# Gate and conv input products in whole banks, the sample's columns through the shift's row products, and a new order of the middle

## The diff under test

The conv input product takes the 1024 prompt columns as two groups of 512, in two banks. The 8 sample columns go beside the shift vector into the strip products that project the shift, and come out by the same transposing product (`pick` now has 10 columns). Both gates of a tile are made together: first two short products of the last 12 columns into a bank of their own, then two groups of 512 columns for each gate, in two banks each. Halves of gt_m and sc_f move behind the conv input, those of sh_f behind and into the output projection, where the token mixing goes too. The orders of ScalarE, VectorE and the weight pieces are changed to match. The diff is cut, in this order: the pieces and banks, the products and their order on TensorE, ScalarE (`s.`, `act.`), VectorE (`v.`, `dve.`).

```diff
 PLACES = [(("sh_m", 0), 2), (("sh_m", 1), 3), (("gt_m", 0), 0), (("gt_m", 1), 1), (("v", 0), 2), (("sc_f", 0), 3),
-          (("sc_f", 1), 0), (("sh_f", 0), 1), (("sh_f", 1), 3), (("yg", 0), 0), (("u", 0), 2), (("out", 0), 1),
+          (("sc_f", 1), 0), (("yg", 0), 1), (("u", 0), 3), (("sh_f", 0), 0), (("sh_f", 1), 2), (("out", 0), 1),
...
-BANKS = [("xr0", (0, 1, 2)), ("xr1", (3, 4, 5))]
+GT_F_BEHIND = (6, 7, 8, 9, 10, 11, 12, 13)
+
+
+BANKS = [("xr0", (0, 1)), ("xr1", (2, 3))]
...
+          ("xr2", (0, 1)), ("gt_m", (6,)), ("gs0", (7,)), ("gr0", (2, 3)), ("gi0", (4, 5)), ("gs1", (7,)),
+          ("gr1", (2, 3)), ("gi1", (4, 5)), ("xr3", (0, 1)), ("gs2", (7,)), ("gr2", (2, 3)), ("gi2", (4, 5)),
+          ("sc_f", (0,)), ("v0", (1,)), ("gs3", (7,)), ("gr3", (2, 3)), ("gi3", (4, 5)), ("v1", (6,)),
+          ("yg0", (0,)), ("yg1", (7,)), ("u0", (0,)), ("vt", (4,)), ("vts", (6,)), ("u1", (1,)), ("ss_rg", (3,)),
+          ("sh_f", (2,)), ("out", (3, 4, 5)), ("mix", (6,)), ("mixs", (7,)), ("ss_sg", (1,)), ("ss_o", (2,)),
+          ("y", (3, 4, 5, 0, 1)), ("ss_y", (2,))]
...
-        def three(name, n):
+        def two(name):
 
             b = USE[name][0]
-            return psum[:, 512 * b:512 * b + 3 * 512].rearrange("p (g n) -> p g n", g=3)[:, :, 0:n]
-
-        groups = lambda t, n: t.rearrange("p (g n) -> p g n", n=n)
+            return psum[:, 512 * b:512 * b + 2 * BANK]
...
-            g.tensor_tensor(pick[:], ident[:, 0:2], ident[:, 32:34], ALU.add).then_inc(S["consts_set"], 1)
+            g.tensor_tensor(pick[:], ident[:, 0:2 + TB], ident[:, 32:34 + TB], ALU.add).then_inc(S["consts_set"], 1)
...
-                bank = three(f"xr{j}", XG)
-                for i in range(3):
+                bank = two(f"xr{j}")
+                for i in range(2):
                     if i == 1 and k == 0:
                         pe.wait_ge(S["x_scaled"], 1)
-                    if i == 2:
-                        pe.wait_ge(S["smp_scaled"], SCALE_OF[k] + 1)
-                    last = mm(bank[:, i, :], w_xr[:, k, P * j:P * j + P], hm[:, k, XG * i:XG * i + XG],
+                    last = mm(bank[:, BANK * i:BANK * i + BANK], w_xr[:, k, P * j:P * j + P], hm[:, k, BANK * i:BANK * i + BANK],
                               start=k == 0, stop=k == KD - 1)
...
             def shift_strips():
 
-                pe.wait_ge(S["sh_ready"], 1)
+
+                pe.wait_ge(S["sh_ready"], 3)
+                pe.wait_ge(S["smp_scaled"], len(SCALES))
...
                 for j in range(JB):
-                    last = mm(bank[:, 2 * j:2 * j + 2], strip_s[:, P * j:P * j + P], pick[:], start=True, stop=True)
+                    last = mm(bank[:, (2 + TB) * j:(2 + TB) * (j + 1)], strip_s[:, P * j:P * j + P], pick[:], start=True, stop=True)
...
-            def gate_product(name, q, j):
+            def gate_products(j):
 
                 pe.wait_ge(S["tap_done"], HALO * (j + 1))
-                claim(pe, f"{name}{j}")
-                bank = three(f"{name}{j}", GG)
-                for i in range(3):
-                    last = mm(bank[:, i, :], gates[:, q, j, :], xc[j][:, GG * i:GG * i + GG], start=True, stop=True)
-                last.then_inc(full_of(f"{name}{j}"), 1)
+                bank = claim(pe, f"gs{j}")
+                for q in range(2):
+                    last = mm(bank[:, TAIL * q:TAIL * q + TAIL], gates[:, q, j, :], xc[j][:, SEQ:SCAN_W], start=True, stop=True)
+                last.then_inc(full_of(f"gs{j}"), 1)
+                claim(pe, f"gr{j}")
+                claim(pe, f"gi{j}")
+                for n in range(2):
+                    t0, t1 = BANK * n, BANK * n + BANK
+                    for q, name in enumerate(("gr", "gi")):
+                        last = mm(two(f"{name}{j}")[:, t0:t1], gates[:, q, j, :], xc[j][:, t0:t1], start=True, stop=True)
+                        if n == 1:
+                            last.then_inc(full_of(f"{name}{j}"), 1)
...
-            gate_product("gr", 0, 0)
+            gate_products(0)
+            inputs(2, 5, 6, 7)
+            gate_products(1)
+            inputs(3, 0, 1, 2)
+            gate_products(2)
+            inputs(3, 3, 4, 5, 6, 7)
             vector_half("gt_m", 1)
-            gate_product("gi", 1, 0)
-            inputs(2, 5, 6)
-            gate_product("gr", 0, 1)
-            inputs(2, 7)
-            gate_product("gi", 1, 1)
-            inputs(3, 0, 1, 2)
             vector_half("sc_f", 0)
-            gate_product("gr", 0, 2)
-            inputs(3, 3)
-            gate_product("gi", 1, 2)
-            inputs(3, 4, 5, 6, 7)
             vector_half("sc_f", 1)
             project_pair("v", 0)
+            gate_products(3)
             project_pair("v", 1)
-            gate_product("gr", 0, 3)
-            vector_half("sh_f", 0)
-            v_by_token("vt", 0, CHUNK)
-            v_by_token("vts", CHUNK, TB)
-            gate_product("gi", 1, 3)
-            vector_half("sh_f", 1)
             project_pair("yg", 0)
             project_pair("yg", 1)
             project_pair("u", 0)
+            v_by_token("vt", 0, CHUNK)
+            v_by_token("vts", CHUNK, TB)
             project_pair("u", 1)
             sum_own("ss_rg", sq_own[:, JB:KD, :], JB, mean_h, {0: (S["rg_sq"], 1)})
-            mix_tokens("mix", 0, CHUNK)
-            mix_tokens("mixs", 1, TB)
-
+            vector_half("sh_f", 0)
...
+                    elif o == 2:
+                        mix_tokens("mix", 0, CHUNK)
+                        mix_tokens("mixs", 1, TB)
+                    elif o == KD - 1:
                         sum_own("ss_sg", sq_own, JB, mean_h, {0: (S["sg_sq"], 1)})
+                        vector_half("sh_f", 1)
...
+                when_full(act, f"gs{j}")
+                s.activation(rr[:, b, SEQ:SCAN_W], bank_of(f"gs{j}")[:, 0:TAIL], ACT.Tanh, bias=half_ra[:, j:j + 1],
+                             scale=0.5).then_inc(S["r_done"], 1)
                 when_full(act, f"gr{j}")
-                s.activation(groups(rr[:, b, 0:3 * GG], GG), three(f"gr{j}", GG), ACT.Tanh, bias=half_ra[:, j:j + 1],
-                             scale=0.5).then_inc(S["r_done"], 1)
-                act.wait_ge(S["r_done"], j + 1)
+                s.activation(rr[:, b, 0:SEQ], two(f"gr{j}"), ACT.Tanh, bias=half_ra[:, j:j + 1], scale=0.5
+                             ).then_inc(S["r_done"], 1)
+                act.wait_ge(S["r_done"], 2 * j + 2)
                 act.sem_inc(free_of(f"gr{j}"), 1)
...
+                act.sem_inc(free_of(f"gs{j}"), 1)
...
             square_a(0)
+            first_tap(2)
             gate_r(1)
             gate_i(1)
-            first_tap(2)
             table_of(ACT.Sqrt)
             roots(0)
             table_of(ACT.Tanh)
             decays(1)
+            square_a(1)
             gate_r(2)
-            square_a(1)
             gate_i(2)
             table_of(ACT.Sqrt)
             roots(1)
             table_of(ACT.Tanh)
+            first_tap(3)
             decays(2)
             square_a(2)
-            first_tap(3)
-            table_of(ACT.Sqrt)
-            roots(2)
-            table_of(ACT.Tanh)
-            with_shift(vT, vT, T_V, ACT.Identity, S["v_scaled"], S["v_done"])
             gate_r(3)
-            for i, (r, use) in enumerate(((P, "vt"), (TB, "vts"))):
-                when_full(act, use)
-                s.activation(v_tok[0:r, i, :], bank_of(use)[0:r, :], ACT.Copy).then_inc(free_of(use), 1)
             gate_i(3)
             decays(3)
             square_a(3)
             table_of(ACT.Sqrt)
+            roots(2)
             roots(3)
+            with_shift(vT, vT, T_V, ACT.Identity, S["v_scaled"], S["v_done"])
+            table_of(ACT.Gelu_apprx_tanh)
+            with_shift(YG, YG, T_YG, ACT.Gelu_apprx_tanh, S["yg_scaled"], S["gelu_done"], (0, 1))
+            for i, (r, use) in enumerate(((P, "vt"), (TB, "vts"))):
+                when_full(act, use)
+                s.activation(v_tok[0:r, i, :], bank_of(use)[0:r, :], ACT.Copy).then_inc(free_of(use), 1)
+            with_shift(YG, YG, T_YG, ACT.Gelu_apprx_tanh, S["yg_scaled"], S["gelu_done"], (2, 3))
+            table_of(ACT.Sqrt)
+
+            def root(use, n):
...
+            act.wait_ge(S["h_kept"], JB)
+            act.wait_ge(S["rg_done"], 3)
+            s.activation(sq_own[:, JB:KD, :], RG[:], ACT.Square).then_inc(S["rg_sq"], 1)
             act.wait_ge(S["v_stat"], 4)
...
+            root("ss_rg", N_RG)
...
-            with_shift(YG, YG, T_YG, ACT.Gelu_apprx_tanh, S["yg_scaled"], S["gelu_done"], (2, 3))
-            table_of(ACT.Sqrt)
...
-                v.tensor_tensor(groups(row[:, b, PROMPT0:PROMPT0 + TOK], XG), three(f"xr{j}", XG), groups(rstd_x[:], XG),
-                                ALU.mult).then_inc(S["row_step"], 1)
+                v.tensor_tensor(row[:, b, PROMPT0:PROMPT0 + SEQ], two(f"xr{j}"), rstd_x[:, 0:SEQ], ALU.mult
+                                ).then_inc(free_of(f"xr{j}"), 1)
```

(150 more changed lines are left out.)

5 lines of the change are left out of this document (removed), and 4 rows, old and new, of the table BANKS.

## The program it belongs to

```python
hm = rms_norm(x, g_mix) * (1.0 + sc_m) + sh_m
xr, yg, u, v = split(hm @ w_in)
xc = causal_conv(xr)                        # width 4
r, i = sigmoid(block_diag(xc, w_ra, b_ra)), sigmoid(block_diag(xc, w_ri, b_ri))
a = exp(8 * r * log_sigmoid(lru_l))
h = scan(a, sqrt(1 - a * a) * i * xc)
merged = [rms_norm(h * gelu(yg), g_rg), rms_norm(u * mix(layer_norm(v)), g_sg)]
x = x + gt_m * (merged @ w_out)
x = x + gt_f * (square(relu((rms_norm(x, g_ffn) * (1 + sc_f) + sh_f) @ w_ff1)) @ w_ff2)
y = rms_norm(x, g_final)
```

## Baseline

| | us |
|---|---|
| time, median of 2 runs | 287.79 (287.44 to 288.14) |
| the profiled execution, its own time | 288.47 |
| its span on the slowest core (all cores 283.9 to 286.9) | 286.9 |
| TensorE matmuls busy | 267.3 (93%) |
| VectorE busy | 148.5 (52%) |
| ScalarE busy | 88.1 (31%) |
| DMA | 80.29 MB, mean 280 GB/s |

### Profiler output for the unedited kernel

One profiled execution on the slowest core, in us unless ns is written; L12 is line 12 of the kernel. 1 busy time (PEld: TensorE's weight loads), 2 busy tenths in 40 slices (PEclk: granted clock), 3 DMA queues, 4 the chain that ended last, 5 costly groups with the idle time before them and its releaser, 6 DMA issues.

```text
span 286.9 us, 5629 instructions; the slowest of 8 cores (283.9 to 286.9 us)
## 1 busy us (share of the span) xinstructions
PE 267.3 (93%) x2088; PEld 225.4 (79%) x2088; DVE 148.5 (52%) x340; ACT 88.1 (31%) x125; POOL 10.9 (4%) x42
## 2 busy tenths in 40 slices
PE   0499999999999999999999999999999999999991
PEld 0356665565555669599899999999999999999991
DVE  0423665748458678668754621113954444441155
ACT  2118673012559787698114200006000000000010
POOL 2000000001210002101000000000000000000000
PEclk9999999999999999999999999999999999999998
DMA  6999999999999918899999999999999999960002
GB/s 128 292 314 328 317 311 315 344 331 327 332 322 333 340 48 292 242 316 321 305 319 347 322 346 339 340 335 340 337 332 347 330 317 306 347 247 0 2 0 79
DMA packets 12683, 80.29 MB, mean 280 GB/s; under 512 B 1312, under 2 KB 3504, under 8 KB 6512
## 3 DMA queue, kind: packets, MB, share of 16 engines
q1 hardware_dynamic: 12400, 79.55, 84.4%
q0 software_dynamic: 112, 0.30, 0.3%
q10 hardware_dynamic: 144, 0.08, 0.1%
HBM read 79.07 MB, written 0.85 MB: 279 GB/s over the span
## 4 chain that ended last, share of the span: by engine, by line
PE 91%; DVE 3%; DMA 3%; issue 1%; ACT 1%; DVEq 1%; ACTq 0%
PE psum L456 21%; PE psum L670 21%; PE psum L654 20%; PE psum L514 8%; PE psum L631 5%; PE psum L475 5%; PE psum L503 5%; DMA par_sb<-par 3%; PE psum L543 2%; PE psum L432 1%; PE psum L486 1%; DVE rs L1081 1%; PE psum L465 1%; PE psum L441 1%; DVE sq_own L1239 1%
## 5 line engine op out<-in xcount | busy, mean ns | idle before, releaser
L456 PE MATMUL psum<-hm,w_xr_sb 128*128 128x344 f32 x192 | 62.4, 472 | 2.2 <-DVE hm L936 1.2
L654 PE MATMUL psum<-hf,ring 128*128 128x138 f32 x512 | 63.0, 280 | 0.0
L670 PE MATMUL psum<-hidden,ring 128*128 128x136 f32 x512 | 61.8, 279 | 0.2 <-issue 0.2
L654 PEld LDWEIGHTS psum<-hf,ring 128*128 128x128 f32 x512 | 61.5, 189 | 0.0
L670 PEld LDWEIGHTS psum<-hidden,ring 128*128 128x128 f32 x512 | 60.4, 190 | 0.4 <-issue 0.4
L456 PEld LDWEIGHTS psum<-hm,w_xr_sb 128*128 128x128 f32 x192 | 36.3, 195 | 23.3 <-issue 7.6
L1260 DVE TENSOR_TENSOR pre<-psum,rs 128x272 f32<-128x272 f32 x16 | 7.0, 440 | 54.1 <-PE psum L654 53.9
L868 ACT ACTIVATE sq_own<-x 128x544 f32<-128x544 f32 (+2 forms) x3 | 1.4, 500 | 78.2 <-DVE x L1094 78.2
L514 PEld LDWEIGHTS psum<-hm,ring 128*128 128x128 f32 x192 | 22.7, 189 | 0.8 <-issue 0.8
L514 PE MATMUL psum<-hm,ring 128*128 128x138 f32 x192 | 23.1, 281 | 0.0
L1251 DVE SCALAR_TENSOR_TENSOR products<-ring,silu_rows 128x1024 f32<-128x1024 f32 x16 | 18.9, 1218 | 0.0
(11 more groups left out here) (147 smaller groups left out, 216.9 us busy)
## 6 DMA issues: line engine op xcount, KB each, us to landing
ring<-pieces SPq DMA_DIRECT2D x32, 1024.0 KB, 20.0
ring<-pieces SPq DMA_DIRECT2D x15, 2048.0 KB, 20.5
xin<-x SPq DMA_DIRECT2D x8, 516.0 KB, 15.6
ring<-scales SPq DMA_DIRECT2D x8, 512.0 KB, 13.4
w_xr_sb<-w_xr SPq DMA_DIRECT2D x8, 256.0 KB, 20.9
cond_rows_sb<-cond_rows SPq DMA_DIRECT2D x1, 1024.0 KB, 23.5
x<-x SPq DMA_DIRECT2D x1, 544.0 KB, 17.3
y<-y_out SPq DMA_DIRECT2D x2, 272.0 KB, 2.1
```

What stands on the lines that cost most here:

```text
L456: last = mm(bank[:, i, :], w_xr[:, k, P * j:P * j + P], hm[:, k, XG * i:XG * i + XG], start=k == 0, stop=k == KD - 1)
L654: last = mm(bank_at(6 + b % 2)[:, EXT * c:EXT * c + EXT], w[:, k, P * c:P * c + P], hf[:, k, :], start=k == 0 and (b > 0 or c == 0), stop= ...
L670: last = mm(tile_at(Y_AT[o]), w[:, c, P * o:P * o + P], hidden[:, b % 2, c, :], start=b == 0 and c == 0 and Y_AT[o][1] == 0, stop=final an ...
```

## Expected

TensorE was taken to bound the kernel where the change acts; its own work at about -0.2 us and seams at +0.4 us meant no measurable change, 287.9 us, range 285.9 to 290.2.

## On the chip

New time over old: 1.0267, so slower.

The changed kernel takes 295.72 us (median of 9 runs, 294.81 to 297.06), the kernel before in the same series 288.18 us (8 runs): a ratio of 1.0267, 95% interval 1.0243 to 1.0291. It is slower by 7.5 us, outside the range on record. In some executions, whatever the kernel, the cores of a die show a lower granted clock and take some per cent longer; the times and ratios given here leave those out.

A forecast was written before the change was run, and what follows sets the result against it.

The forecast's parts named there:

- DMA has some 30 us left at the end, so later pieces should cost nothing: Weight loading: DMA's spare time at the kernel's end, some 30 us, was taken to make later weight pieces free.
- The slower end: Output projection: last weight piece late behind all u products, VectorE 2 us late; some 3 us, 290.8 us; over 2% slower 0.04.
- TensorE's own work: TensorE's products: savings on conv input, gates and half vectors against added tail instructions, about -0.2 us in sum.
- Four instructions of 512 columns: Conv input: four should take 1.71 to 1.73 us against 1.74 for six of 344, saving 0.4 to 1.0 us over 32 products.
- Both gates of a tile: Gate products on TensorE: wider instructions should save about 0.2 us over the eight products.
- The tails: Gates on TensorE: 16 added tiny instructions should cost 1.6 us at most, taken as 1.1 us.
- Putting three half vectors together: TensorE's order: grouping them removes two seams with strip products, saving 0.4 us.
- The seam: TensorE: a group ahead of a strip product was said to take 1.94 instead of 1.75 us.
- The waits at the seams of TensorE and VectorE: New TensorE waits at the first gate, for merged and in the output projection, summed to +0.4 us.
- The wait at the first gate: First gate on TensorE: some 0.3 us may show, as VectorE must make the sample's rows ahead of it.
- The wait for merged: TensorE's wait for merged: grows from 0.6 us to 1 to 1.5, as TensorE gets earlier by more than VectorE.
- The mixing inside the output projection: Output projection: token mixing moved inside it may add 0.3 us.

## Looking back

### Why the prediction was wrong

The forecast was 287.9 us, no measurable change; measured were 295.72 us against 288.18. Slower by over 2% had been given a chance of 0.04. The main cause is weight pieces that came too late in the new order. On the slowest core TensorE waited 5.3 us for the first piece of the output projection, 4.8 us of it after its other input was ready, and in that gap its clock fell from 2.4 to 1.2 GHz (granted clock 0.50 from 144 to 148 us), so that the next 24 instructions took 5.69 instead of 2.95 us. 4.8 + 2.7 = 7.5 us, of the 8.6 us between the two profiled executions (their spans, and their own times, 288.47 and 297.06).

**"DMA has some 30 us left at the end, so later pieces should cost nothing": the step that failed.** The slack at the end says nothing of a piece that is wanted in the middle. The change uses gt_m's second half 30 us later (at about 103 instead of 74 us). That half holds the slot of the next piece in an in-order queue, so nothing was issued from 68.7 to 103.7 us, DMA stood empty for some 14 us, and five pieces of 2 MB, where it had been three, had to come in the 39 us up to the output projection, at 215 to 327 GB/s in the slices of that stretch. The order of pieces and slots was in the diff, and the page before already had a slice at 48 GB/s, in which the queue waited for a slot. Runs bear it out: with gt_m's half early again, or with sh_f's second half loaded behind the output pieces, the first output piece was in time (TensorE waited 0.43 us for merged, none for the piece). Neither alone mended the kernel (294.02 and 292.9 us), as the second output piece, whose slot u leaves only at 133 to 135 us, was then late by 2.15 and 1.77 us. With gt_m early and that piece in an earlier slot no core waited for a piece, and the kernel took 290.38 us, a ratio of 1.0101 instead of 1.0267, although this edit brought a wait of 1.5 us for a PSUM bank. So 1.7 of the 2.7 per cent went with the late pieces and the clock behind them, and more if the new wait is taken off.

**The slower end was named for another piece, and too small.** It had the last output piece wait for all u products and land late, with VectorE 2 us late, 3 us in all. On the slowest core it was the first output piece that came late, and not by its slot but by the pieces ahead of it. The last one came late as forecast on three other cores (0.95 to 1.64 us) and in the two runs above, where it was issued on demand: at 134.9 us in the first of them, to land 11.4 us later. And what a gap of TensorE costs beyond itself, the clock, was in no term. With the gap filled by 4 us of needless products the kernel took 293.07 us, a ratio of 1.0179: the low clock alone cost about 2.5 us.

**TensorE's own work, forecast at -0.2 us: about +0.4 us.** Four instructions of 512 columns take 1.72 us (8.59 for 20) instead of six of 344 in 1.74, which saves 0.02 for each of 32 products, 0.6 us. Both gates of a tile take 3.53 us, before 2 times 1.75, so nothing was saved there, where 0.2 was said. The tails cost 0.35 us for a tile and 0.58 for the first, 1.6 us where 1.1 was said. Putting three half vectors together, said to save 0.4 us, saved about 0.6 (5.32 us for the three instead of three times 1.86, and two seams of 0.2). The seam was read at the wrong place: the gate group of 1.94 us at 92.14 us stands behind a strip product and not ahead of one, and the group ahead of one at 119.01 us took 1.75 us. The Trainium skill, "TensorE: Matmul & The Clock Gate", section "Wait — 56ns, not 53.3ns?", has N ÷ 2.4 GHz plus about 2.5 ns from matmul to matmul; with two cycles for each column of these float32 instructions (an estimate) that is 429 ns at 512 columns and 289 at 344, and the traces show 430 and 290. Wide instructions save little more than that small fixed part.

**The waits at the seams of TensorE and VectorE, forecast at +0.4 us: about +0.8 us.** The forecast's own terms (0.3 at the first gate, 0.4 to 0.9 more for merged, 0.3 for the mixing) add up to 1.0 to 1.5 us and not to 0.4. The wait at the first gate became 0.4 us (0.3 said), and there was 0.3 us more ahead of the shift's product. TensorE came to the recurrent group's sum 3.2 us earlier (134.71 instead of 137.86; 4 said) and VectorE to its inverse 2.8 us earlier (136.54 instead of 139.36; 2 to 3 said). The wait for merged behind them did not grow from 0.6 to 1 to 1.5 us: it was 0.43 us where the piece was in time, as sh_f's first half (1.93 us) now fills TensorE there in place of the mixing (1.66 us). The mixing inside the output projection, forecast at 0.3 us, did bring a wait of 0.3 us, in another place. The gated group's sum moved behind it, from three outputs ahead of the end of the first half to the end itself, and the second half, which had begun without a wait, now waits 0.32 us for its merged, in this trace and in four of the six runs.

What is left of the two profiled executions beside the 7.5 us is 1.1 us, and these terms (0.4 of own work, 0.4, 0.3 and 0.3 of waits, 0.2 less for merged) add up to about 1.2. Beside the two runs in which all pieces are in time it is more: 2.9 us, of which 1.5 are the bank wait that the edit brought, and with that wait taken away 2.8 us, of which 0.6 are waits of its edits. So the rest is 1 to 2 us. No run isolates it, and start-up alone moves by as much: at TensorE's start the second strip product and the group behind it took 2.48 us on one core of the changed kernel and 3.61 on another.

### What to carry to other kernels

When a product is moved, follow its weight's slot: the move also delays the load that takes the slot next, and in an in-order queue everything behind it. Count the bytes that must land between the moment when the queue can go on and the moment when each piece is wanted, and put the piece that is wanted first ahead of pieces that can wait. Idle DMA time at the end is no slack for the middle, and a gap of 5 us on a TensorE that bounds the kernel cost some 2.5 us of clock here besides.

### What the runs showed of the hardware that was not expected

- A gap of 5.3 us on TensorE was followed by some 5 us at half the clock although it was fully busy again at once; gaps of 4.2 to 4.5 us did the same on three other cores.
- Gaps of 2.1 to 2.6 us went both ways, and not by their length. Behind 2.15 us 32 instructions took 6.95 us, behind 2.27 us 5.61, and behind 2.22 us 24 took 4.68, all with the clock at half for a part. Behind 2.62 us (another core of the run with gt_m's half early) 32 took 3.94, behind 2.07 us 24 took 3.02, and behind 2.24 us a vector half took its usual 1.93, all at full clock. Two gaps of 1.3 to 1.7 us, some 7 us apart, left the clock at full on two cores.
- Within one execution the cores of a chip came out in two groups: 287.3 to 288.4 us and 292.5 to 295.5 us. The four of the later group are those that waited 4.2 to 5.3 us for the first output piece and had the clock fall in that wait; TensorE had also begun later there (at 8.4 to 9.4 us, on the others at 6.1 to 7.3).
- Adding 3.97 us of needless TensorE work made the kernel 2.5 us faster.
- The second output piece, issued on demand at 134.9 us, took 11.4 us to land, although 2 MB at the 300 to 340 GB/s of the stream are 6 to 7 us. DMA moved 2.5 MB from 138 to 146 us (344, 311, 253 and 334 GB/s in steps of 2 us), more than the piece, so other transfers had a share of that time.
